# Norm roots by token in four columns, spread to rows by a second product

### What does this kernel compute?

```python
def rms_norm(x, g):
    xf = x.astype(jnp.float32)
    y = xf * lax.rsqrt(jnp.mean(xf * xf, axis=-1, keepdims=True) + EPS)
    return (y * g.astype(jnp.float32)).astype(x.dtype)

# first block, layer l
h = rms_norm(x, mix_norm_g[l]); proj = h @ w_in[l]
merged = concat([rms_norm(gm, branch_norm_g[l, 0]), rms_norm(at, branch_norm_g[l, 1])])
x = x + merged @ w_out[l]
x = x + memory_cross_attention(rms_norm(x, xattn_norm_g[l]), mem_n, ...)
# second block, layer i: mixer (layer 0) or neighbourhood attention (layer 1), then
h = h + conv_ffn(h, ffn_norm[i], ...)
h = h + per_layer_embedding(h, p[i], ple_norm[i], ...)
```

### What does the change do?

The sum of squares is made the stationary operand and a single column of ones the moving one, so that the sums of 128 tokens come out as one column; four such products give four columns. Root and reciprocal are taken of those columns. Then each column, broadcast along the free dimension, is multiplied by the identity, which puts the inverse roots of 128 tokens into 128 columns on every partition; ScalarE copies these rows out of PSUM. TensorE issues the spreading three source tiles into the next unit, or before it where a bank has to be freed by the norm's user. In staggered jobs the sum is issued ahead of the second unit's last tile. For the norm in grid columns the squares are written in grid order. The diagonal scratch and its extraction fall away.

```diff
         def root(norm):
-            act.wait_ge(self.spread, norm.n + 1)
+            act.wait_ge(self.summed, norm.n + 1)
...
-            act.activation(self.roots(norm)[0], self.K.psum[:, norm.bank % self.banks, 0:norm.n_tok], ACT.Sqrt,
+            row, col = self.roots(norm)
+            bank = self.K.psum[:, norm.bank % self.banks, :]
+            act.activation(col[:, 0:norm.n_tok // P], bank[:, 0:norm.n_tok // P], ACT.Sqrt,
                            bias=self.K.eps[:, norm.eps:norm.eps + 1], scale=norm.inv_n).then_inc(self.rooted, 1)
+            act.wait_ge(self.spread, norm.n + 1)
+            act.copy(row, bank[:, 0:norm.n_tok]).then_inc(self.row_kept, 1)
...
         def root(norm):
             row, col = self.roots(norm)
             dve.wait_ge(self.rooted, norm.n + 1)
-            dve.reciprocal(row, row).then_inc(self.inverse, 1)
-            if norm.by_token:
-                dve.wait_ge(self.inverse, norm.inverted - 1)
-                for t in range(norm.n_tok // P):
...
-                    ins = dve.tensor_tensor_reduce(out=diag, in0=mine, in1=unit,
-                                                   scale=1.0, scalar=0.0, op0=ALU.mult, op1=ALU.add,
-                                                   accum_out=col[:, t:t + 1])
...
-            dve.wait_ge(self.inverse, norm.inverted)
+            dve.reciprocal(col[:, 0:norm.n_tok // P], col[:, 0:norm.n_tok // P]).then_inc(self.inverse, 1)
+            dve.wait_ge(self.row_kept, norm.n + 1)
...
+        def sum_by_token(norm):
...
+            pe.wait_ge(self.added, norm.added)
+            bank_free(norm.bank)
+            for t in range(norm.n_tok // P):
+                ins = pe.matmul(self.K.psum[:, norm.bank % self.banks, t:t + 1], self.sums[:, norm.n % 2, t * P:(t + 1) * P],
+                                self.K.ones[:, 0:1], start=True, stop=True)
+            ins.then_inc(self.summed, 1)
+            summed_norms.append(norm)
+
+        def spread_roots(norm):
+            pe.wait_ge(self.inverse, norm.inverted)
+            for t in range(norm.n_tok // P):
+                ins = pe.matmul(self.K.psum[:, norm.bank % self.banks, t * P:(t + 1) * P],
+                                self.roots(norm)[1][:, t:t + 1].to_broadcast([P, P]), self.K.ident, start=True, stop=True)
+            ins.then_inc(self.spread, 1)
...
                 if ks[0] == unit.ks[0] == 0:
+                    if summed_norms and job.bank[i] >= self.banks and self.held[job.bank[i] - self.banks][0] is summed_norms[0].user:
+                        spread_roots(summed_norms.pop())
                     bank_free(job.bank[i])
...
+                    if summed_norms and m == min(self.BETWEEN, len(unit.ks)) - 1:
+                        spread_roots(summed_norms.pop())
...
             for norm in unit.spreads:
-                if not self.K.constants_awaited:
-                    pe.wait_ge(self.K.constants_landed, 16)
-                    self.K.constants_awaited = True
-                pe.wait_ge(self.added, norm.added)
-                bank_free(norm.bank)
-                pe.matmul(self.K.psum[:, norm.bank % self.banks, 0:norm.n_tok], self.K.ones, self.sums[:, norm.n % 2, 0:norm.n_tok],
-                          start=True, stop=True).then_inc(self.spread, 1)
+                if norm not in early:
+                    sum_by_token(norm)
...
                 product(unit, range(n - 1, n), True)
+                for norm in unit.spreads:
+                    sum_by_token(norm)
+                    early.append(norm)
                 product(other, range(n - 1, n), True)
...
                 if i < 2 * KT:
-                    root = by_rows(r[0])
+                    root = cut(r[0])
```

More of the change, by code:

```diff
@@ L277 @@
     SEMS = ("source_hi_ready", "source_lo_ready", "source_used", "weights_hi_ready", "weights_lo_ready", "product_ready",
-            "emptied_act", "emptied_dve", "squared", "squares_added", "sums_spread", "roots_ready",
-            "inverse_roots_ready", "rescaled", "act_link", "dve_link", "pool_link", "first_hi_ready", "first_lo_ready")
-    BLOCKS, ROOTS, SHARE = 4, 3, 2
+            "emptied_act", "emptied_dve", "squared", "squares_added", "sums_by_token", "roots_ready",
+            "inverse_roots_ready", "roots_spread", "root_rows_kept", "rescaled", "act_link", "dve_link", "pool_link",
+            "first_hi_ready", "first_lo_ready")
+    BLOCKS, ROOTS, SHARE, BETWEEN = 4, 3, 2, 3
     def __init__(self, K, ctx, jobs, norms, sems, slots=9, banks=8):
@@ L284, in __init__ @@
         (self.src_hi, self.src_lo, self.src_used, self.w_hi, self.w_lo, self.ready, em_act, em_dve, self.squared,
-         self.added, self.spread, self.rooted, self.inverse, self.rescaled, self.alink, self.dlink, self.plink,
+         self.added, self.summed, self.rooted, self.inverse, self.spread, self.row_kept, self.rescaled, self.alink,
+         self.dlink, self.plink,
          self.first_hi, self.first_lo) = sems
@@ L297, in __init__ @@
             self.root_col = K.sbuf(ctx, "root_columns", [P, self.ROOTS, TT])
-            self.diag = K.sbuf(ctx, "root_diagonal", [P, P])
         self.lay_out()
@@ L381, in lay_out @@
         for norm in self.norms:
-            inv += 1 + norm.by_token
+            inv += 1
             norm.inverted = inv
@@ L537, in square @@
                 act.wait_ge(self.added, self.squares[q - 2][2])
-            act.activation(self.square[:, q % 2, 0:norm.n_tok], norm.src(k)[:, 0:norm.n_tok], ACT.Square,
+            there, here = (by_columns, by_grid_rows) if norm.by_grid_column else (lambda a: a, lambda a: a)
+            act.activation(there(self.square[:, q % 2, 0:norm.n_tok]), here(norm.src(k)[:, 0:norm.n_tok]), ACT.Square,
                            scale=1.0 if norm.weight is None else norm.weight[:, k:k + 1]).then_inc(self.squared, 1)
         def root(norm):
-            act.wait_ge(self.spread, norm.n + 1)
+            act.wait_ge(self.summed, norm.n + 1)
             if norm.n >= self.ROOTS:
@@ L593, in root @@
             dve.wait_ge(self.rooted, norm.n + 1)
-            dve.reciprocal(row, row).then_inc(self.inverse, 1)
-            if norm.by_token:
-                dve.wait_ge(self.inverse, norm.inverted - 1)
-                for t in range(norm.n_tok // P):
[L598 to L601, removed]
-                    ins = dve.tensor_tensor_reduce(out=diag, in0=mine, in1=unit,
-                                                   scale=1.0, scalar=0.0, op0=ALU.mult, op1=ALU.add,
-                                                   accum_out=col[:, t:t + 1])
-                    if t < norm.n_tok // P - 1:
-                        link(ins)
-                ins.then_inc(self.inverse, 1)
-            dve.wait_ge(self.inverse, norm.inverted)
+            dve.reciprocal(col[:, 0:norm.n_tok // P], col[:, 0:norm.n_tok // P]).then_inc(self.inverse, 1)
+            dve.wait_ge(self.row_kept, norm.n + 1)
             if norm.gain is not None:
@@ L625, in gpsimd @@
             if norm.n >= 2:
-                pool.wait_ge(self.spread, norm.n - 1)
+                pool.wait_ge(self.summed, norm.n - 1)
             done = norm.added - len(norm.tiles) + 1
@@ L642, in bank_free @@
             if job is None:
-                pe.wait_ge(self.rooted, i.n + 1)
+                pe.wait_ge(self.row_kept, i.n + 1)
             else:
                 self.kept(pe, job, i)
+        summed_norms, early = [], []
+        def sum_by_token(norm):
+            if not self.K.constants_awaited:
+                pe.wait_ge(self.K.constants_landed, 16)
+                self.K.constants_awaited = True
+            pe.wait_ge(self.added, norm.added)
[11 more added lines that the diff above has]
+            ins.then_inc(self.spread, 1)
         def product(unit, ks, finish):
@@ L3034, in by_columns, with by_grid_rows @@
     return a.rearrange("p (c r) -> p r c", c=GRID_W)
+def by_grid_rows(a):
+    return a.rearrange("p (r c) -> p r c", c=GRID_W)
 def by_rows(a):
@@ L3263, in upto_attention @@
                           made_by=of_na.made_by, wait_made=of_na.wait_made,
-                          view=(by_columns, lambda a: a.rearrange("p (r c) -> p r c", c=GRID_W)))
+                          view=(by_columns, by_grid_rows))
                 of_na.by_grid_column = qkv.staggered = True
```

### Where does the old version spend its time?

The page is one execution under the profiler, slowest core; times in us unless marked ns, Lnnn a source line. Parts: engine busy times, 40 slices in busy tenths (PEclk is TensorE's granted clock), DMA queues, the critical chain, the costliest instruction groups (busy, mean ns, idle before and its releaser), DMA issues. The chain is left out here.

```text
span 3599.7 us, 55822 instructions
## 1 busy us (share of the span) xinstructions
PE 3336.4 (93%) x23830; PEld 2328.6 (65%) x23830; DVE 1813.5 (50%) x2866; ACT 1116.6 (31%) x1879; POOL 252.5 (7%) x210
## 2 busy tenths in 40 slices
PE   8989799998898988999999788889999999899999
PEld 6687444332667753333258688857888878588887
DVE  4654423222565543332254766576664562866635
ACT  3643300000354330000032433124333433743423
POOL 1011000000101100000020222201000110010001
PEclk9999899999999998999999899999999999999999
DMA  5131389999413127999952000012222222222222
GB/s 186 48 117 71 118 341 427 427 428 427 169 48 117 71 79 325 427 427 427 428 195 104 3 3 3 3 36 100 94 94 88 100 94 82 66 94 94 94 88 77
DMA packets 54390, 595.59 MB, mean 165 GB/s; under 512 B 5760, under 2 KB 10112, under 8 KB 16512
## 3 DMA queue, kind: packets, MB, share of 16 engines
q1 hardware_dynamic: 54144, 592.03, 41.0%
HBM read 589.91 MB, written 2.10 MB: 164 GB/s over the span
## 5 line engine op out<-in xcount | busy, mean ns | idle before, releaser
L683 PE MATMUL psum<-source_hi,weights_hi 128*128 128x512 f32 (+1 forms) x2352 | 921.1, 392 | 54.1 <-DVE weights_lo L570 38.5
L683 PE MATMUL psum<-source_lo,weights_hi 128*128 128x512 f32 (+1 forms) x2352 | 909.2, 387 | 0.0
L683 PE MATMUL psum<-source_hi,weights_lo 128*128 128x512 f32 (+1 forms) x2352 | 909.1, 387 | 0.0
L683 PEld LDWEIGHTS psum<-source_hi,weights_hi 128*128 128x128 f32 x2352 | 447.6, 190 | 157.5 <-DVE weights_lo L570 47.3
L570 DVE TENSOR_TENSOR weights_lo<-weight_ring,weights_hi 128x1024 fp32r<-128x1024 f32 (+4 forms) x321 | 351.0, 1101 | 321.2 <-ACT weights_hi L518 320.4
L683 PEld LDWEIGHTS psum<-source_lo,weights_hi 128*128 128x128 f32 x2352 | 448.0, 190 | 89.2 <-issue 3.1
L683 PEld LDWEIGHTS psum<-source_hi,weights_lo 128*128 128x128 f32 x2352 | 447.0, 190 | 88.8
L518 ACT CAST weights_hi<-weight_ring 128x1024 fp32r<-128x1024 f32 (+4 forms) x321 | 296.8, 935 | 612.8 <-PE psum L683 600.3
L1867 DVE TENSOR_TENSOR x<-psum,x 128x512 f32<-128x512 f32 x250 | 160.5, 685 | 207.0 <-PE psum L1714 207.0
L632 POOL TENSOR_TENSOR sums_of_squares<-squares 128x512 f32<-128x512 f32 (+1 forms) x17 | 27.7, 1630 | 2497.7 <-ACT squares L538 2497.7
L1678 PE MATMUL psum<-lent_weights,branches 128*64 128x512 f32 x800 | 182.1, 597 | 3.6 <-DMA lent_weights<-in_w_gate 2.5
(11 more groups left out here) (389 smaller groups left out, 4614.8 us busy)
## 6 DMA issues: line engine op xcount, KB each, us to landing
lent_weights<-in_w_down SPq DMA_DIRECT2D x26, 2048.0 KB, 18.7
lent_weights<-in_w_up SPq DMA_DIRECT2D x24, 2048.0 KB, 20.2
lent_weights<-in_w_gate SPq DMA_DIRECT2D x22, 2048.0 KB, 18.7
weight_ring<-in_ffn_w_up SPq DMA_DIRECT2D x22, 2048.0 KB, 7.9
weight_ring<-in_w_gate SPq DMA_DIRECT2D x20, 2048.0 KB, 16.5
weight_ring_first<-in_w_up SPq DMA_DIRECT2D x20, 2048.0 KB, 18.2
weight_ring<-in_w_up SPq DMA_DIRECT2D x16, 2048.0 KB, 20.4
weight_ring<-in_w_down SPq DMA_DIRECT2D x16, 2048.0 KB, 19.3
```

Of the source, the lines that this page charges most:

```text
L683: ins = pe.matmul(ps, a, b, start=k == 0 and q == 0, stop=k == job.rows // P - 1 and q == 2)
```

### How long did it take before?

| what | value |
|---|---|
| time, median of 3 | 3603.81 us (3602.83 to 3604.36) |
| time of the profiled execution | 3600.94 us |
| its span | 3599.7 us |
| TensorE busy | 3336.4 us (93%) |
| TensorE weight loads busy | 2328.6 us (65%) |
| VectorE busy | 1813.5 us (50%) |
| ScalarE busy | 1116.6 us (31%) |
| GpSimd busy | 252.5 us (7%) |
| granted TensorE clock, mean | 0.971 |

### What happened to the run time?

New time over old: 1.0086, so slower.

The changed kernel takes 3633.99 us (median of 3 runs, 3628.69 to 3644.1) against 3603.81 us before: a ratio of 1.0086, 95% interval 1.007 to 1.0102. It is slower by 30 us. The profiled execution, the fastest of the three, has a span of 3627.4 us, 27.7 us over the span of before.

The account below looks back on a forecast made before the run. The prediction took TensorE, busy 93% of the span, to set the time. It summed 21 - 2 - 8 = +11 us, plus a little for new mid-unit waits, to 3616 us, range 3598 to 3634.

Parts of the forecast that it names:

- TensorE is the limit, and the reciprocal beside it costs nothing: Around a norm TensorE already works on the next products during VectorE's 3.35 us reciprocal, so removing that reciprocal gains nothing there.
- The short products cost 2.3 us more per norm, 21 us in nine norms: On TensorE, sixteen weight loads take about 3.2 us against 0.9 us by rows; +21 us over nine TensorE-limited norms.
- The start of each layer gains 1 us: At each layer's first evacuation, where TensorE stood 6.35 us for a bank, shorter root work gains 1 us each.
- The memory chain gets back 4 us per layer: Of TensorE's 10.0 us wait for VectorE's weights, perhaps 4 us per layer goes; the added products hide in the rest.
- A little for TensorE now waiting on ScalarE and VectorE in mid-unit, 2 us after the sum: TensorE's new mid-unit wait on ScalarE and VectorE, 2 us after the sum, adds only a little to +11 us.

### Why was the prediction wrong?

The forecast was 3616 us, 12 us over the kernel before; it came to 30 us, at the very top of the range given. The main cause of the 30 us is a new wait in TensorE's own queue. The change splits a norm into two TensorE steps with a trip through ScalarE and VectorE between them, and puts the second step nine to twelve passes behind the first, and right behind it in the layers' first chains and for the attention branch. Where ScalarE or VectorE had other work queued ahead of the root, TensorE stood still although later passes were ready: nine waits of together 29.5 us that the kernel before did not have, 27.7 us of them in the memory chains of the two layers and the first chain of the second block. With the spreading products of the seven norms of those chains issued one or two units later, and the same products otherwise, the kernel took 3606.03 us against 3603.06 us before, and 1.8 us of such waits was left. A part of what came back is the granted clock, which stood at 0.50 around the long waits.

The Trainium skill ("TensorE: Matmul & The Clock Gate", section "Architectural detail: the array is 16× 32×32, not 1× 128×128") says that TensorE's queue is a partial reorder window, which can pull weight loads ahead of products that are under way. The trace agrees: in the 7.80 us pause not one of the following passes was run.

Step by step:

- *TensorE is the limit, and the reciprocal beside it costs nothing.* Right. VectorE's busy time fell by 60 us and the time rose. (The 3.35 us reciprocal stood fifteen times in the kernel before, not seventeen; the two norms of 256 tokens had one of 1.75 us. The passes go on every 0.23 us, not 0.22.) With the root of one norm taken 11 us earlier in the kernel before, its time did not change (3601.3 us against 3603.06, interval of the ratio 0.9987 to 1.0005).
- *The short products cost 2.3 us more per norm, 21 us in nine norms.* The mechanism was right, the size was not. Sixteen parts at 0.2 us made 3.2 us; they took 0.81 us for the sum and 0.81 us for the spreading, 0.10 us a part, and about 0.1 us more on the pass behind each. Against the sum product by rows, at about 0.9 us as forecast, each of seven norms where TensorE alone is the limit (the two of the queries and the five of the second block's rest) lost 1.0 us. The 0.2 us came from two weight loads that a product of 512 columns kept apart: their spacing was that of the products, not of the loads. The Trainium skill (same page, section "LDWEIGHTS (loading the stationary operand)") gives a load's time in ns as the columns divided by 1.2, an estimate of 107 ns for 128 columns; the 101 ns spacing measured here is close to it, and each load's own row still shows about 190 ns, so a row's length is not its pace.
- *The start of each layer gains 1 us.* Too small in the second layer. The wait for the first evacuation fell from 6.35 us to 1.4 us plus 1.19 us before the spread in the first layer, and from 6.22 us to 1.4 us plus 0.56 us in the second. Over the chain and the attention behind it that was 2.1 us in the first layer (2.9 us with the start of the kernel) and 7.5 us in the second. Of the 7.5 us, 3.2 us came at the wait and 1.8 us on the nine passes behind it, where this time the clock stayed at its upper level (see the last section). That was in part luck: the other kernels with the same chain gained 3.8 to 6.5 us there.
- *The memory chain gets back 4 us per layer.* The forecast was a net gain, and the sign was wrong: the chains lost 8.5 and 9.1 us. The relief was real, the wait for VectorE's weights in the first of them fell from 10.0 to 3.3 us (5.2 us with the spreading moved back). But 9.3 us of waiting for root columns came in its place, with passes at the lower clock around it. With the spreading moved back the chains gained 4.3 and 2.6 us, which is about what had been forecast for them.
- *A little for TensorE now waiting on ScalarE and VectorE in mid-unit, 2 us after the sum.* This is the step that failed. It was named and then given about 1 us without a row behind it; it was nine waits of 29.5 us. Its price could have been seen in the trace of the kernel before: the gap from the sum product to the root. In the second block's first chain the sum began at 1852.34 us and the root at 1863.95 us, 11.6 us, against 2 us of passes that the new order leaves in between; for the memory norm of the first layer it was 6.3 us from the sum (189.34 us) to the reciprocal (195.65 us). The root there stands in ScalarE's program behind eight squares of another norm; in each memory chain two of the three reciprocals stand behind a 2.29 us piece of weights on VectorE, and the third waits for a root that stands behind four squares. The lateness was harmless while TensorE did not need the root; a run shows that for the second block's chain alone.

The two largest errors were opposite in sign: about 12 us too much for the products (nine norms at 2.3 instead of 1.0 us), about 28 us too little for the waits, the clock around them not counted. The starts of the layers, which gained some 10 us in this trace against 2, hid part of it.

### What carries over to other kernels?

When a small computation is split so that the engine that sets the time has to come back to it, look up in the trace when the other engines really reach their part of it, not how long that part lasts: a 0.26 us root and a 0.18 us reciprocal cost 7.80 us because eight squares stood ahead of them. Put the second step later in the busy engine's order, as far as the first reader of its result allows; here one or two units later was worth 28 us, and no other distance was tried. And price short products by the spacing of starts in a run of such products, not by the length of one row.

### What did the runs show of the hardware?

A pause can cost more than its length. In the second layer's first chain the kernel before stood for 6.22 us and then ran at a mean granted clock of 0.73 for 7 us, a mixture of the 1.2 and 2.4 GHz levels; the changed kernel paused there for 0.56 and 1.4 us and stayed at 1.00. The window of before behind the pause (window, length, busy time and instructions of TensorE, its weight loads, VectorE, ScalarE and GpSimd, then granted clock, DMA share, GB/s):

```profile
953.00:960.00 7.00, 7.00 (x24) 5.56 (x24) 4.92 (x6) 2.95 (x3) 0.00 (x0) 0.73 0.00 0
```

and of the changed kernel:

```profile
952.00:957.00 5.00, 3.04 (x22) 2.60 (x21) 1.02 (x3) 0.85 (x2) 0.00 (x0) 1.00 0.88 354
957.00:961.00 4.00, 4.00 (x18) 3.29 (x19) 1.95 (x3) 2.52 (x2) 0.00 (x0) 1.00 0.11 45
```

It does not follow that so short a pause is safe. With the final norm's squares one step later, an edit that touches nothing here, the same two pauses of 0.56 and 1.4 us were followed by a stretch at 0.50 (window of TensorE alone):

```profile
960.00:963.00 3.00, 3.00 (x8) 0.50 0.06 22
```

A float32 product with a single moving column is as long in the queue as one with 128 columns: 0.81 us for eight parts of either. That points to the weight loads, of which there are eight in each.
